# Storing new keys and values in pieces, with each later write waiting for its own store

## The chip, the cores and the metric

The kernel runs on the 8 cores of one Trainium2 chip. The same program runs on each core on its own part of the data; the cores don't exchange anything during the run. The time is the device time of one execution in microseconds (us), that of the slowest core. A program's own time and the time of one profiled execution are both used below; the second is the one whose rows are shown.

## The reference

One inference step of a two-layer decoder, for a prompt of 512 tokens and 8 sampled tokens (one per core), model width 1024, FFN width 2816, 16 heads of 64. The first layer mixes tokens by stick-breaking attention, the second by a causal convolution module. What matters here is the first layer's attention and its outputs:

```python
for i in range(DEPTH):
    x = x + 0.5 * swiglu(rmsnorm(x), ffn1...)
    h = rmsnorm(x)
    if i == 0:                                   # attention
        q, k, v = (h @ w_qkv) split; q, k = rmsnorm(q), rmsnorm(k)
        x = x + sb_attend(q, k, v, bias) @ w_o   # sampled token: keys and values of the cache too
        new_k, new_v = k, v                      # outputs of the step
    else:
        x = x + conv_module(h)                   # 31 taps, LayerNorm, silu
    x = x + 0.5 * swiglu(rmsnorm(x), ffn2...)
    x = x + sigmoid(rmsnorm(x) @ wg) * (p[i] @ wp)
```

All weights and activations are float32. The new keys and values of the prompt and of the sampled tokens are outputs, as are the final activations and the convolution's last inputs.

## The kernel before

**Work on a core.** Each core owns 64 prompt tokens and one sampled token. The first FFN and the keys and values are computed for all 516 token columns on every core; from the queries on, only the core's active 96 columns are computed (64 own ones, 30 before them for the convolution, the sampled one and one of padding).

**Weights.** They stream in as 170 units of 1 MB (128 partitions x 2048 float32), in the order of use, each by one DMA that SyncE issues (`raw(u)`). Every unit is split in two on the way: ScalarE rounds it to w_hi (`hi`), VectorE subtracts to get w_lo (`lo`), and TensorE makes three matmuls where one would be exact (hi x hi, lo x hi, hi x lo). A place of the raw ring is free for the next unit when `lo` of its unit is done; w_hi and w_lo have three places each, freed when TensorE has used a unit (`unit_used`). The raw ring has four places in w_raw. From the output projection to the end of the second active FFN, and again from the end of the convolution on, four more in w_more are added, so eight units can be on the way.

**Order.** Each engine's program is written out by hand; a table `SCHEDULE` interleaves the half tiles of keys and values with the attention of 16 heads. Keys end as `k_t` (normed by VectorE in `keys_normed`, counted by `k_ok`). Values are turned tile by tile by TensorE and copied by ScalarE into `v_tok` (`values_copied`, counted by `v_ok`), with the sampled token's column into `v_s` (`vs_ok`). Steps named `value_t` are those copies; the fifth of eight comes in step 26 of 32, the sixth in step 28, the last at the very end.

**Memory shared over time.** Stages reuse SBUF. The active FFN's `n_t`, `n_hi`, `n_lo` and `b_tok` lie on `k_t`. `b_hi` and `b_lo` lie on `v_tok`; of the core's own rows of `v_tok`, which are stored, only `b_lo` from its third block on takes memory. `v_s` is memory of its own.

**Stores and who waits for them.** After the whole schedule ScalarE issues three DMAs in a row: `out_k` (128 partitions, 8 tiles of 66 columns, so 1024 rows of 264 bytes), `out_v` (64 rows of 4 KB) and `out_vs` (4 KB in pieces of 32 bytes). The last two count into one semaphore, `v_out`. Two functions wait for `k_out` 16 and `v_out` 32 before their first write in the active stage: `gained` on VectorE (it makes `n_t`, lines 1473 to 1481) and `normed_block` on ScalarE (it makes `n_hi`, L1061). GpSimd waits for `v_out` 32 before it loads p, the convolution's state and its taps (L1743 to L1745).

**The active stage.** `projection(0)` uses 4 units; VectorE adds the result to the residual `x_tok` half by half (`x_added`, L1467), TensorE turns a half (`x_turned`), `gained` multiplies by the norm's gain, `normed_block` makes n_hi (ScalarE) and n_lo (VectorE, L1484), and the FFN's 33 units begin. In VectorE's program of the projection `gained` and `normed_block` stand ahead of one more `lo` and the residual's second half. `hidden_hi` and `hidden_lo` (L1502) split the FFN's hidden blocks into b_hi and b_lo. Then follow `ple` (5 units), a second FFN (33), the convolution (8), its projection (4), a third FFN (33) and `ple` (5).

Of the kernel before, what the change touches and what calls it, by code (L numbers as in the profile page):

```python
# [28 lines left out]
P = 128  # L29
D = 1024  # L30
KD = D // P
FF = 2816
KF = FF // P
SEQ = 512
OWN = SEQ // CORES
# [10 lines left out]
PG = 4  # L46
# [112 lines left out]
    32: (("out", 12), ("out", 13), ("turned", 15), ("value_t", 7), ("out", 14), ("out", 15), ("hi", 0), ("lo", 0),),  # L159
}  # L160
RINGED = ("sums", "later", "sample")


def schedule():
# [22 lines left out]
def finishes():  # L187
# [22 lines left out]
    for what, t in SCHEDULE:  # L210
        if what == "half" and t % 2:
            ends(t % 4 == 3, U_KEY + t // 4 + 1)
        elif what in RINGED:
            ends(False, 0)
# [6 lines left out]
for step in SCHEDULE:  # L221
    if step[0] in RINGED or step[0] == "half" and step[1] % 2:
        OUT_KV[KV[step[1] // 2] if step[0] == "half" else step] = OUT_Q + 1 + len(OUT_KV)
# [14 lines left out]
def build_program():  # L238
# [18 lines left out]
    out_k = dram("out_k", [P, KD, OWN + 2], kind="ExternalOutput")  # L257
    out_v = dram("out_v", [OWN, D], kind="ExternalOutput")
    out_vs = dram("out_vs", [P, KD], kind="ExternalOutput")
# [4 lines left out]
    with ctx:  # L264
# [3 lines left out]
        def sem(name):  # L268
            return ctx.enter_context(nc.semaphore(name))
# [19 lines left out]
        v_s = sb("v_s", [P, KD])  # L289
# [28 lines left out]
        k_t, = stage_memory(0, ("k_t", [P, KD, T], F32))  # L318
# [58 lines left out]
            "glu_ok", "g_mm", "g_ok", "gs_ok", "tp_pool", "tp_act", "tp_dve", "red_ok", "sum_mm", "ys_ok", "yz_ok",  # L377
            "yb_ok", "y_mm", "ln_ok", "ln_log", "yn_ok", "yn_mm", "c_ok", "c_hi_ok", "c_lo_ok"))

        conv_out, k_out, v_out, y_out = sem("conv_out"), sem("k_out"), sem("v_out"), sem("y_out")  # L380


        def halves(row):
# [62 lines left out]
        def flat(view):  # L446
            return view.rearrange("p a b -> p (a b)")
# [16 lines left out]
        @block.sync  # L464
        def _(sp):
            half = UNIT // 2
            sp.dma_start(raw(0)[:, 0:half], weights[0][:, 0:half]).then_inc(gates_in, 16)
            sp.wait_ge(gates_in, 16)
            sp.dma_start(raw(0)[:, half:], weights[0][:, half:]).then_inc(raw_in[0], 16)
            sp.wait_ge(x_in[1], 16)  # L470
            for u in range(1, UNITS):
                if u == MORE_FROM[0]:
                    sp.wait_ge(unit_used, U_OUT)
                if u == MORE_FROM[1]:
                    sp.wait_ge(red_ok, len(SUMMED))
                    sp.wait_ge(sum_mm, len(PE_SUMMED))
                if RAW_BEFORE[u] is not None:
                    split_wait(sp, RAW_BEFORE[u])
                sp.dma_start(raw(u), weights[u]).then_inc(raw_in[RAW_PLACE[u]], 16)
                if u == 1:  # L480
                    sp.dma_start(con[:, :], consts).then_inc(const_in, 16)
            for b in range(2):
                sp.wait_ge(x_ok, 12 + b + 1)
                sp.dma_start(out_y[:, b * NB:(b + 1) * NB], x_tok[:, b * NB:(b + 1) * NB]).then_inc(y_out, 16)
            sp.wait_ge(y_out, 32)
            sp.wait_ge(k_out, 16)
            sp.wait_ge(v_out, 32)


        @block.tensor  # L490
# [373 lines left out]
        def _(act):  # L864
# [106 lines left out]
            def values_copied(m):  # L971
                act.wait_ge(v_mm, m + 1)
                act.activation(v_tok[:, :, m * P:(m + 1) * P], ps[:, 7, :].rearrange("p (c f) -> p c f", c=PG),
                               ACT.Copy).then_inc(v_ok, 1)
                act.activation(v_s[:, m:m + 1], sq[:, m % 2, SEQ:SEQ + 1], ACT.Copy).then_inc(vs_ok, 1)
# [39 lines left out]
            def sample_hi():  # L1015
                wait_out(act, OUT_SAMPLE)
                act.activation(o_hi[:, :, QN:QN + 1], sample_out(), ACT.Copy).then_inc(os_ok, 1)

            act.wait_ge(bias_ok, 2)
            for what, n in SCHEDULE:  # L1020
                if what == "half":
                    if n % 2 and KV[n // 2][0] == "k":
                        key_squares(KV[n // 2][1])
                elif what == "hi":
                    hi()
                elif what == "query_t":
                    queries_copied()
                elif what == "sums" and n % 2:
                    if n > 1:
                        act.preload_act_table_set(LOG_EXP)  # L1030
                    key_factor(n - 1)
                    key_factor(n)
                    if n == 5:
                        sample_softplus()
                    if n == 7:
                        sample_weights()
                    act.preload_act_table_set(SIGMOIDS)
                elif what == "scores":
                    sigmoids(n)
                elif what == "turned":  # L1040
                    weights_copied(n)
                elif what == "out" and n % 2:
                    pair_hi(n // 2)
                elif what == "value_t":
                    values_copied(n)
                elif what == "sampled":
                    sample_hi()
            act.wait_ge(k_ok, KD)
            act.dma_start(out_k, k_t[:, :, SEQ - OWN:SEQ + 2]).then_inc(k_out, 16)
            act.wait_ge(v_ok, KD)  # L1050
            act.dma_start(out_v, v_tok[P - OWN:P, PG - 1, :]).then_inc(v_out, 16)
            act.wait_ge(vs_ok, KD)
            act.dma_start(out_vs, v_s[:, :]).then_inc(v_out, 16)


            def normed_block(n, b):
                act.wait_ge(n_t_ok, 2 * n + b + 1)
                if n == 0:
                    act.wait_ge(k_out, 16)
                    act.wait_ge(v_out, 32)  # L1060
                act.activation(n_hi[:, 4 * b:4 * b + 4, :], n_t[:, 4 * b:4 * b + 4, :], ACT.Copy).then_inc(n_hi_ok, 1)  # L1061

            def hidden_hi(i, j):
# [158 lines left out]
            def projection(event):  # L1222
                for n in range(3):
                    hi()
                normed_block(event, 0)
                bank()
                bank()

            projection(0)
            ffn(0)  # L1230
            ple(0)
            ffn(1)
# [7 lines left out]
        def _(dve):  # L1240
# [232 lines left out]
            def gained(n, b):  # L1473

                if n == 0:
                    dve.wait_ge(k_out, 16)
                    dve.wait_ge(v_out, 32)
                dve.wait_ge(n_mm, 2 * n + b + 1)
                dve.tensor_tensor(n_t[:, 4 * b:4 * b + 4, :], ps[:, 6 + b, 0:4 * A].rearrange("p (k a) -> p k a", k=4),
                                  gain_tile(ACTIVE_NORMS[n], b), ALU.mult).then_inc(n_t_ok, 1)  # L1480
# [17 lines left out]
            def hidden_lo(i, j):  # L1498
                n, width = 6 * i + j, 4 if j < 5 else 2
                dve.wait_ge(b_hi_ok, n + 1)  # L1500
                out = flat(b_lo[:, 4 * j:4 * j + width, :])
                dve.tensor_tensor(out, ps[:, 4 + n % 2, 0:width * A], flat(b_hi[:, 4 * j:4 * j + width, :]).bitcast(F32),  # L1502
                                  ALU.subtract).then_inc(b_lo_ok, 1)
# [171 lines left out]
        def _(pool):  # L1675
# [63 lines left out]


            pool.wait_ge(x_ok, 2)
            pool.wait_ge(v_out, 32)
            pool.dma_start(p_t[:, :, :], pt).then_inc(late_in, 16)  # L1743
            pool.dma_start(s_conv[:, :, 0:HALO], state).then_inc(late_in, 16)
            pool.dma_start(taps[:, :, :], taps_in).then_inc(late_in, 16)  # L1745
# [145 lines left out]
```

## Time and profile before

| | us |
|---|---|
| median of 3 runs | 1032.57 |
| lowest and highest of them | 1031.28, 1077.59 |
| span of the profiled execution, slowest core (core 0) | 1027.4 |
| spans of the eight cores | 1009.4 to 1027.4 |

The span runs from a core's first instruction to its last. Of the profiled execution no time but this span is given; what lies around it is taken as the median less the span, 1032.57 - 1027.4 = 5.2 us. Over the span TensorE's matmuls are busy for 948.5 us (92%), VectorE for 653.7 (64%), ScalarE for 489.8 (48%) and GpSimd for 113.2 (11%). Matmuls are pipelined and their ends are modelled, so a busy TensorE is not one at its peak. The weight queue moves 178.99 of the 187.69 MB. PE is TensorE, DVE VectorE, ACT ScalarE, POOL GpSimd, SP SyncE; a q behind an engine's name is its sequencer, for instance as it issues a DMA. The chain that ended last is followed back from the last instruction, at each step to what released it.

### The profile page before, as it was taken

The numbers are of one execution on the slowest core, as the hardware profiler recorded it, in microseconds if no ns is written. First come the engines' busy times: TensorE is split into PE (matmuls) and PEld (weight loads), VectorE is DVE, ScalarE is ACT, GpSimd is POOL, SyncE is SP. The second block draws the span as 40 slices with busy tenths as digits, with TensorE's granted clock in tenths as the row PEclk, the third lists the DMA queues.
The fourth block names the chain that finished last, engine by engine and source line by source line (L and its number), as shares of the span: only waits on it lengthen the run. The fifth ranks groups of instructions, "written<-read, shape, count | busy, mean of one in ns | idle before, by whom it ended". The sixth has DMA issues, their size and how long they took to land.

```text
span 1027.4 us, 15794 instructions; the slowest of 8 cores (1009.4 to 1027.4 us)
## 1 busy us (share of the span) xinstructions
PE 948.5 (92%) x6102; PEld 798.5 (78%) x6102; DVE 653.7 (64%) x527; ACT 489.8 (48%) x497; POOL 113.2 (11%) x66
## 2 busy tenths in 40 slices
PE   3999999999999999999998939999999987799997
PEld 3999999999999999888786726776667756566664
DVE  6634433344323456657656538999999999788886
ACT  3422212223112234354652418777787773577665
POOL 5000000000000017032224000000000045200000
PEclk9999999999999999999998969999999997799999
DMA  8532222322232222712311579999999981699993
GB/s 262 168 100 107 83 83 82 113 94 82 88 119 83 83 83 83 246 63 103 123 43 41 179 190 307 341 342 344 336 347 344 307 286 73 92 326 342 343 344 134
DMA packets 28889, 187.69 MB, mean 183 GB/s; under 512 B 4576, under 2 KB 4832, under 8 KB 7184
## 3 DMA queue, kind: packets, MB, share of 16 engines
q1 hardware_dynamic: 24992, 178.99, 52.4%
q0 software_dynamic: 1408, 4.89, 1.4%
q10 hardware_dynamic: 2416, 2.81, 1.0%
q8 instruction: 50, 0.82, 0.3%
q14 instruction: 23, 0.19, 0.1%
HBM read 185.50 MB, written 1.18 MB: 182 GB/s over the span
## 4 chain that ended last, share of the span: by engine, by line
PE 68%; DMA 14%; DVE 9%; issue 4%; ACT 3%; ACTq 1%; DVEq 0%; SPq 0%
PE ps L497 44%; PE ps L568 19%; DMA w_more<-weights 10%; DVE w_lo L1251 4%; DMA out_vs<-v_s 2%; ACT w_hi L876 2%; PE ps L638 2%; DMA x<-xt 1%; DVE sg_m L1366 1%; PE ps L659 1%; DVE taps_g L1601 1%; DVE y_raw L1606 1%; PE ps L598 1%; PE ps L649 1%; DVE taps_s L1593 0%
## 5 line engine op out<-in xcount | busy, mean ns | idle before, releaser
L1251 DVE TENSOR_TENSOR w_lo<-w_raw,w_hi 128x2048 fp32r<-128x2048 f32 x112 | 263.2, 2358 | 67.0 <-ACT w_hi L876 66.3
L876 ACT ACTIVATE w_hi<-w_raw 128x2048 fp32r<-128x2048 f32 x113 | 215.4, 1910 | 112.6 <-PE ps L497 74.2
L497 PE MATMUL ps<-h_hi,w_hi 128*128 128x258 f32 x960 | 199.4, 290 | 16.5 <-DVE h_lo L1257 14.7
L497 PE MATMUL ps<-h_lo,w_hi 128*128 128x258 f32 x960 | 196.0, 286 | 0.0
L497 PE MATMUL ps<-h_hi,w_lo 128*128 128x258 f32 x960 | 195.1, 285 | 0.0
L568 PE MATMUL ps<-w_hi,n_hi 128*96 128x512 f32 x328 | 134.1, 409 | 37.1 <-DVE n_lo L1484 22.0
L497 PEld LDWEIGHTS ps<-h_hi,w_hi 128*128 128x128 f32 x960 | 151.0, 192 | 20.2 <-issue 19.8
L497 PEld LDWEIGHTS ps<-h_lo,w_hi 128*128 128x128 f32 x960 | 151.9, 193 | 0.0
L497 PEld LDWEIGHTS ps<-h_hi,w_lo 128*128 128x128 f32 x960 | 150.8, 192 | 0.0
L1251 DVE TENSOR_TENSOR w_lo<-w_more,w_hi 128x2048 fp32r<-128x2048 f32 x56 | 127.2, 2287 | 18.4 <-ACT w_hi L876 18.0
L568 PE MATMUL ps<-w_hi,n_lo 128*96 128x512 f32 x328 | 131.7, 401 | 0.0
L568 PE MATMUL ps<-w_lo,n_hi 128*96 128x512 f32 x328 | 130.9, 399 | 0.0
L876 ACT ACTIVATE w_hi<-w_more 128x2048 fp32r<-128x2048 f32 x56 | 107.1, 1915 | 37.6 <-PE ps L568 19.2
L568 PEld LDWEIGHTS ps<-w_hi,n_hi 128*96 128x96 f32 x328 | 54.1, 165 | 67.3 <-issue 46.4
L1305 DVE TENSOR_TENSOR ur<-ps,r_bc 128x516 f32<-128x516 f32 x22 | 15.3, 695 | 91.9 <-PE ps L497 91.9
L568 PEld LDWEIGHTS ps<-w_lo,n_hi 128*96 128x96 f32 x328 | 54.4, 166 | 24.1
L497 PE MATMUL ps<-a_lo,w_hi 128*128 128x258 f32 x352 | 71.1, 283 | 0.0
L497 PE MATMUL ps<-a_hi,w_hi 128*128 128x258 f32 x352 | 71.1, 283 | 0.0
L497 PE MATMUL ps<-a_hi,w_lo 128*128 128x258 f32 x352 | 71.0, 283 | 0.0
L568 PEld LDWEIGHTS ps<-w_hi,n_lo 128*96 128x96 f32 x328 | 54.2, 165 | 20.2
L936 ACT ACTIVATE a_hi<-prod 128x516 fp32r<-128x516 f32 x22 | 14.0, 636 | 113.0 <-DVE prod L1310 113.0
L497 PEld LDWEIGHTS ps<-a_lo,w_hi 128*128 128x128 f32 x352 | 54.8, 190 | 0.0
(205 smaller groups left out, 1148.1 us busy)
## 6 DMA issues: line engine op xcount, KB each, us to landing
w_raw<-weights SPq DMA_DIRECT2D x113, 1024.0 KB, 8.2
w_more<-weights SPq DMA_DIRECT2D x56, 1024.0 KB, 13.8
x<-xt ACTq DMA_DIRECT2D x4, 516.0 KB, 10.6
w_raw<-weights SPq DMA_DIRECT2D x2, 512.0 KB, 7.5
out_y<-x_tok SPq DMA_DIRECT2D x2, 192.0 KB, 2.1
con<-consts SPq DMA_DIRECT2D x1, 320.0 KB, 8.8
out_k<-k_t ACTq DMA_DIRECT2D x1, 264.0 KB, 25.7
out_v<-v_tok ACTq DMA_DIRECT2D x1, 256.0 KB, 25.2
```

The source lines that it names most:

```text
L497: ins = pe.matmul(ps[:, s + b, 0:HALF], wt[:, u % SPLIT, w], mv[:, k, b * HALF:(b + 1) * HALF], start=first and n == 0, stop=last and n == 2)
L568: ins = pe.matmul(out, st[:, k, :], wt[:, u % SPLIT, w0:w0 + width], start=first and n == 0, stop=last and n == 2)
L598: ins = pe.matmul(ps[:, banks_of(o) + b, 0:HALF], head_ones, prod[:, m % 2, b * HALF:(b + 1) * HALF], start=True, stop=True)
L638: pe.matmul(ps[0:QN, 4 + h % 2, :], q_t[r, hp, 0:QN], k_t[r, hp, 0:SEQ], start=True, stop=False)
L649: ins = pe.transpose(ps[:, 6, c * QN:(c + 1) * QN], sg_p[0:QN, h % 3, c * P:(c + 1) * P], ident[0:QN, 0:QN])
L659: ins = pe.matmul(ps[r, 7, 0:QN], v_tok[:, c, h * HD:(h + 1) * HD], a_t[:, h % 2, c, :], start=c == 0, stop=c == PG - 1)
L876: act.activation(w_hi[:, u % SPLIT, :], raw(u), ACT.Copy).then_inc(split_hi, 1)
L936: act.activation(a_hi[:, f, :], prod[:, q % 2, :], ACT.Copy).then_inc(a_hi_ok, 1)
L1251: dve.tensor_tensor(w_lo[:, u % SPLIT, :], raw(u), w_hi[:, u % SPLIT, :].bitcast(F32), ALU.subtract).then_inc(split_lo, 1)
L1305: dve.tensor_tensor(halves(ur[:, :]), slot(o + 1), halves(r_bc[:, :]), ALU.mult).then_inc(evac, 1)
L1366: dve.tensor_tensor_scan(row, row, zero_row, 1.0, ALU.mult, ALU.max).then_inc(scan_ok, 1)
L1601: dve.tensor_tensor(taps_g[:, TAP_SLOT[k], :, :], windows(k), tap_cols(k, k + 1).broadcast_to([P, OWN, TAPS]), ALU.mult).then_inc(tp_dve, 1)
```

## The change

The keys' store is issued behind the fifth value copy in place of the end of the schedule, and the values' store is cut in two: the first six tiles (768 of 1024 columns) behind the sixth copy, the last two at the end. The store of v_s gets a semaphore of its own and moves behind `projection(0)` on ScalarE. `gained` and `normed_block` wait for the keys' store only, GpSimd for no store at all, and VectorE waits for both pieces of the values in the second `hidden_lo`. SyncE waits for the new semaphore at the end of the kernel. No arithmetic changes.

```diff
--- before.py
+++ after.py
@@ -159,6 +159,7 @@
     32: (("out", 12), ("out", 13), ("turned", 15), ("value_t", 7), ("out", 14), ("out", 15), ("hi", 0), ("lo", 0),),
 }
 RINGED = ("sums", "later", "sample")
+KEYS_STORED, EARLY_VALUES = 4, 6
 
 
 def schedule():
@@ -377,7 +378,7 @@
             "glu_ok", "g_mm", "g_ok", "gs_ok", "tp_pool", "tp_act", "tp_dve", "red_ok", "sum_mm", "ys_ok", "yz_ok",
             "yb_ok", "y_mm", "ln_ok", "ln_log", "yn_ok", "yn_mm", "c_ok", "c_hi_ok", "c_lo_ok"))
 
-        conv_out, k_out, v_out, y_out = sem("conv_out"), sem("k_out"), sem("v_out"), sem("y_out")
+        conv_out, k_out, v_out, vs_out, y_out = (sem(n) for n in ("conv_out", "k_out", "v_out", "vs_out", "y_out"))
 
 
         def halves(row):
@@ -485,6 +486,7 @@
             sp.wait_ge(y_out, 32)
             sp.wait_ge(k_out, 16)
             sp.wait_ge(v_out, 32)
+            sp.wait_ge(vs_out, 16)
 
 
         @block.tensor
@@ -1016,6 +1018,10 @@
                 wait_out(act, OUT_SAMPLE)
                 act.activation(o_hi[:, :, QN:QN + 1], sample_out(), ACT.Copy).then_inc(os_ok, 1)
 
+            def values_stored(first, last):
+                c = slice(first * P, last * P)
+                act.dma_start(out_v[:, c], v_tok[P - OWN:P, PG - 1, c]).then_inc(v_out, 16)
+
             act.wait_ge(bias_ok, 2)
             for what, n in SCHEDULE:
                 if what == "half":
@@ -1043,21 +1049,22 @@
                     pair_hi(n // 2)
                 elif what == "value_t":
                     values_copied(n)
+                    if n == KEYS_STORED:
+                        act.wait_ge(k_ok, KD)
+                        act.dma_start(out_k, k_t[:, :, SEQ - OWN:SEQ + 2]).then_inc(k_out, 16)
+                    if n == EARLY_VALUES - 1:
+                        act.wait_ge(v_ok, EARLY_VALUES)
+                        values_stored(0, EARLY_VALUES)
                 elif what == "sampled":
                     sample_hi()
-            act.wait_ge(k_ok, KD)
-            act.dma_start(out_k, k_t[:, :, SEQ - OWN:SEQ + 2]).then_inc(k_out, 16)
             act.wait_ge(v_ok, KD)
-            act.dma_start(out_v, v_tok[P - OWN:P, PG - 1, :]).then_inc(v_out, 16)
-            act.wait_ge(vs_ok, KD)
-            act.dma_start(out_vs, v_s[:, :]).then_inc(v_out, 16)
+            values_stored(EARLY_VALUES, KD)
 
 
             def normed_block(n, b):
                 act.wait_ge(n_t_ok, 2 * n + b + 1)
                 if n == 0:
                     act.wait_ge(k_out, 16)
-                    act.wait_ge(v_out, 32)
                 act.activation(n_hi[:, 4 * b:4 * b + 4, :], n_t[:, 4 * b:4 * b + 4, :], ACT.Copy).then_inc(n_hi_ok, 1)
 
             def hidden_hi(i, j):
@@ -1227,6 +1234,8 @@
                 bank()
 
             projection(0)
+            act.wait_ge(vs_ok, KD)
+            act.dma_start(out_vs, v_s[:, :]).then_inc(vs_out, 16)
             ffn(0)
             ple(0)
             ffn(1)
@@ -1474,7 +1483,6 @@
 
                 if n == 0:
                     dve.wait_ge(k_out, 16)
-                    dve.wait_ge(v_out, 32)
                 dve.wait_ge(n_mm, 2 * n + b + 1)
                 dve.tensor_tensor(n_t[:, 4 * b:4 * b + 4, :], ps[:, 6 + b, 0:4 * A].rearrange("p (k a) -> p k a", k=4),
                                   gain_tile(ACTIVE_NORMS[n], b), ALU.mult).then_inc(n_t_ok, 1)
@@ -1498,6 +1506,8 @@
             def hidden_lo(i, j):
                 n, width = 6 * i + j, 4 if j < 5 else 2
                 dve.wait_ge(b_hi_ok, n + 1)
+                if n == 1:
+                    dve.wait_ge(v_out, 32)
                 out = flat(b_lo[:, 4 * j:4 * j + width, :])
                 dve.tensor_tensor(out, ps[:, 4 + n % 2, 0:width * A], flat(b_hi[:, 4 * j:4 * j + width, :]).bitcast(F32),
                                   ALU.subtract).then_inc(b_lo_ok, 1)
@@ -1739,7 +1749,6 @@
 
 
             pool.wait_ge(x_ok, 2)
-            pool.wait_ge(v_out, 32)
             pool.dma_start(p_t[:, :, :], pt).then_inc(late_in, 16)
             pool.dma_start(s_conv[:, :, 0:HALO], state).then_inc(late_in, 16)
             pool.dma_start(taps[:, :, :], taps_in).then_inc(late_in, 16)
```

## Rows read from the trace of the kernel before

**Rows 1.** Cores: span and mean granted clock of the slowest.
```profile
core 0: 1027.4 us, clock 0.969
```

**Rows 2.** The chain that ended last, in order of time: start, length, what.
```profile
584.13 24.58 DMA out_vs<-v_s
...
610.97 6.92 PE ps L568 x18
...
643.45 11.10 PE ps L568 x48
```

**Rows 3.** Waits, 575 to 622: engine, line, releaser, us, times, longest.
```profile
DVE n_t L1479 <- DMA out_vs<-v_s: 14.7, 1, 14.7
```

**Rows 4.** Timeline, 572 to 622, all engines: start, length, instruction, idle before.
```profile
582.54 0.65 ACTq L1049 DMA_DIRECT2D out_k<-k_t  x1
...
584.13 1.32 ACTq L1053 DMA_DIRECT2D out_vs<-v_s  x1
...
586.29 1.92 ACT L876 ACTIVATE w_hi<-w_raw 128x2048 fp32r<-128x2048 f32 x1 [1.91 <-PE ps L568]
...
591.91 2.27 DVE L1251 TENSOR_TENSOR w_lo<-w_raw,w_hi 128x2048 fp32r<-128x2048 f32 x1
...
594.93 0.40 PE L568 MATMUL ps<-w_lo,o_hi 128*96 128x512 f32 x1
...
610.26 0.56 DVE L1484 TENSOR_TENSOR n_lo<-n_t,n_hi 128x384 fp32r<-128x384 f32 x1 [0.83 <-ACT n_hi L1061]
```

**Rows 5.** DMA issues: KB each, us from issue to landing.
```profile
out_k<-k_t ACTq DMA_DIRECT2D x1, 264.0 KB, 25.7
out_v<-v_tok ACTq DMA_DIRECT2D x1, 256.0 KB, 25.2
```

**Rows 6.** Windows: us, busy by engine, granted clock, DMA share, GB/s.
```profile
584.00:595.00 11.00, 10.72 (x50) 7.26 (x48) 8.06 (x5) 6.13 (x4) 0.00 (x0) 1.00 1.00 288
595.00:609.00 14.00, 0.33 (x2) 0.00 (x0) 0.12 (x1) 0.00 (x0) 0.00 (x0) 0.66 0.83 233
609.00:617.00 8.00, 6.03 (x15) 4.09 (x16) 6.67 (x6) 2.85 (x3) 2.70 (x4) 0.53 0.34 86
620.00:640.00 20.00, 19.41 (x87) 13.29 (x86) 16.88 (x14) 18.06 (x15) 0.00 (x0) 1.00 0.97 314
643.00:683.00 40.00, 40.00 (x185) 28.29 (x184) 35.94 (x23) 30.45 (x22) 0.00 (x0) 1.00 1.00 340
900.00:1000.00 100.00, 94.44 (x415) 63.23 (x414) 82.56 (x55) 70.84 (x51) 0.00 (x0) 1.00 1.00 339
```

**Rows 7.** Timeline of ScalarE, 540 to 563.
```profile
542.23 0.68 ACT L986 ACTIVATE sg_m<-ps,minus_bias 94x512 f32<-94x512 f32 x1 [0.56 <-PE ps L639]
...
562.11 0.48 ACT L997 ACTIVATE a_t<-ps 128x376 f32<-128x376 f32 x1 [5.76 <-PE ps L659]
```

**Rows 8.** Timeline of VectorE, 609 to 640.
```profile
614.33 2.27 DVE L1251 TENSOR_TENSOR w_lo<-w_more,w_hi 128x2048 fp32r<-128x2048 f32 x1
618.49 2.29 DVE L1251 TENSOR_TENSOR w_lo<-w_more,w_hi 128x2048 fp32r<-128x2048 f32 x1 [1.89 <-ACT w_hi L876]
...
622.85 4.49 DVE L1251 TENSOR_TENSOR w_lo<-w_more,w_hi 128x2048 fp32r<-128x2048 f32 x2
```

**Rows 9.** Timeline of VectorE, 536 to 584.
```profile
549.49 3.40 DVE L1366 TENSOR_TENSOR_SCAN sg_m<-sg_m,zero 94x512 f32<-94x512 f32 x1
```

**Rows 10.** Instructions on w_raw, 796 to 804.5: count, first and last start.
```profile
L479 SPq DMA_DIRECT2D w_raw<-weights x4: 327/328/328, 796.3 to 804.3; - x4
...
DMA to landing us min/median/max: 16.1/16.5/16.8
```

**Rows 11.** Timeline of ScalarE, 811 to 823.
```profile
822.41 1.92 ACT L876 ACTIVATE w_hi<-w_raw 128x2048 fp32r<-128x2048 f32 x1 [0.86 <-PE ps L568]
```

**Rows 12.** Waits of ScalarE, 880 to 1015.
```profile
ACT w_hi L876 <- DMA w_more<-weights: 18.4, 16, 3.1
```

**Rows 13.** Timeline of VectorE, 640 to 652.
```profile
644.75 0.55 DVE L1502 TENSOR_TENSOR b_lo<-ps,b_hi 128x384 fp32r<-128x384 f32 x1
```

## The prediction

> **What bounds the kernel now.** I began with the cores, to know whose time counts: core 0 is the slowest, and its 1027.4 us are the span that is profiled [rows 1]. The median of the three runs shown, 1032.57 us, lies 5.2 us above that span; I carry these 5.2 us unchanged and subtract what the change saves inside the span.
>
> Next the chain that ended last, in order of time. Nearly all of it is matmuls, but between attention and the first active FFN there is one piece of 24.6 us that is a DMA: the store of v_s, 4 KB [rows 2]. The view of waits says who sits there: VectorE's first n_t multiply, 14.7 us [rows 3]. The timeline gives the picture around it [rows 4]. ScalarE issues the keys at 582.5, the values just behind and v_s at 584.1. The output projection runs on beside them; its last matmul starts at 594.9. VectorE's last useful work, a weight split, ends at 591.91 + 2.27 = 594.2. Then nothing moves until the store lands at 584.13 + 24.58 = 608.7: n_t shares memory with the keys, and `gained` waits for both store semaphores. Behind that one wait stand the rest of VectorE's queue (the next weight split, the second half of the residual), ScalarE's n_hi, and TensorE, whose next matmul starts at 610.97 [rows 2].
>
> Why does a 4 KB store take 24.6 us? Keys and values took 25.7 and 25.2 us [rows 5], so the three landed within a microsecond of each other, at about 608.2 to 608.7. The small one didn't cost its own bytes; it came after the 1024 key rows of 264 bytes, and these went through DMA engines that were fully busy with the weight prefetch (share 1.00 from 584 to 595) [rows 6].
>
> **The change, part by part.** *Removed: the wait.* The keys are final long before the end of the schedule. They now leave ScalarE's queue right after the fifth value tile, ahead of the sigmoid that starts at 542.23 [rows 7]. Even with the longest landing of a store here, 25.7 us [rows 5], they would be out at about 568, before 594.2. So `gained` no longer waits, and it can start when VectorE is free, at 594.2: that saves the 14.7 us which the profile names [rows 3].
>
> *Removed with it: a cold TensorE.* After its idle time TensorE ran at a granted clock of 0.53 in 609 to 617, nearly all of it the lower level, 1.2 GHz [rows 6]: its first 18 matmuls took 6.92 us, where 48 take 11.10 us later, thus 4.16 for 18 [rows 2]. With 1 us of idle in place of 15.6 the clock should stay, which is worth up to 2.76 us. But VectorE must keep up. In that stretch it was almost full: between n_lo (610.26) and the pair of splits at 622.85 its longest idle time was 1.89 us, waiting for ScalarE's split, which itself waited for the slow TensorE [rows 4, 8]. Only those 1.89 us can be squeezed. I take 1.9, not 2.8.
>
> Engines alone: 14.7 + 1.9 = 16.6 us earlier from the fifth FFN unit on.
>
> *Added: two early issues on ScalarE.* An issue took 0.65 us for the keys and 1.32 at most [rows 4]. The keys' issue delays the sigmoid of 542.23, whose scan VectorE starts at 549.49 only [rows 7, 9]; the cover is some 5 us, and if it were gone the price is 0.65. The six value tiles are issued in ScalarE's idle time of 5.76 us before 562.11 [rows 7]. Both waits ahead of them (all keys normalised, six tiles copied) are already met in ScalarE's own order or by VectorE's work of 10 us before, so nothing queues behind them. Cost: 0, bound 0.65 + 1.32 = 2.0.
>
> *Moved: the last store pieces.* At 582.5 one issue replaces three, ahead of the split of 586.29, which waits for TensorE anyway [rows 4]: 0. The issue of v_s now comes behind the first n_hi, ahead of the split of the third FFN unit on ScalarE; 1.32 us there. VectorE turned to that unit at 614.33, 4.1 us after the start of n_lo at 610.26 [rows 4, 8], because it splits the unit before and adds the residual first. ScalarE, done with n_hi when n_lo starts, would need 1.32 + 1.92 = 3.2 us: hidden by 0.8 us, bound 1.3 if that cover fails. GpSimd's loads of p, state and taps keep their place behind the residual, lose only the wait for the values, and move with it.
>
> *Where the stall goes: the weights.* This decides how much survives. Weights land in a ring of eight 1 MB units and the prefetch used the stall to fill it. Without the stall, is the DMA late next? Up to the convolution the weights arrived earlier than needed, but with ever less to spare: the unit issued at 804.3 took 16.8 us, so it was there at 821.1, and its split started at 822.41 [rows 10, 11]; 1.3 us of reserve. So the engines can start 16.6 us earlier for all the units of two FFNs only if the DMA delivers earlier too. It can, by the time it wasted around the stall. Full rate is 340 GB/s (643 to 683) [rows 6]. It moved 288 in 11 us, 233 in 14, 86 in 8 and 314 in 20 [rows 6]. Missing: 11 x 52 + 14 x 107 + 8 x 254 + 20 x 26 = 4622 KB, or 13.6 us at 340. The reasons for the loss go away: the key rows leave in a quiet time, and the splits that free ring places no longer wait for the store. With the reserve, 13.6 + 1.3 = 14.9 us.
>
> The Trainium skill speaks of a higher supply: "HBM Reference", section "Specifications (TRN2)", gives about 358 GB/s for each core of a pair when both stream. By that the ring would never run dry and the saving would be the engines' 16.6 us; the trace shows 340 and 339 in the long stretches [rows 6], so I do not use it.
>
> So the saving lies between 14.9 (the DMA binds late in the second FFN) and 16.6 (it never does). I take 15.5, nearer to the lower end, because in that stretch the share was 1.00 and the reserve really shrank.
>
> *After the FFNs.* The convolution follows its inputs and shifts along. The last FFN waits for weights (ScalarE's splits wait 18.4 us in 16 times for one of the two rings alone) [rows 12], but its stream begins when the convolution lets go of its memory, so it begins earlier by the same amount, and nothing is given back. Cores that stalled for less gain less; core 0 sets the time.
>
> Sum: 1032.6 - 15.5 = **1017 us**, 1.5% less, where about 2% is what a measurement of this kernel tells from no change. The saving's bounds of 14.9 and 16.6 give 1016 to 1017.7; one uncovered issue of each kind (2.0 and 1.3, less likely) reaches to 1021, and a clock saving of 2.8 to 1015. The forecast's own range is 1015 to 1020.
>
> **Rivals.** *The weights bind for real.* If the streams of the cores, now closer together in time, get less than 340 GB/s, the ring runs dry early and part of the stall comes back as small waits of ScalarE's splits for DMA. For it: share 1.00 and a reserve of 1.3 us [rows 6, 10, 11]. Against: the stream keeps 339 even over the last 100 us. Some 70 units arrive between the stall and the convolution, 1049 KB at 340 GB/s or 3.08 us each; 2% less is 70 x 3.08 x 0.02 = 4.3 us, 3% is 6.5. Saving 9 to 13 us, 1020 to 1024.
>
> *More than the stall comes back.* If the clock and VectorE give the full 2.8, and the DMA keeps pace at the skill's figure, 17.5; another 3 us could come from the last stream, if the cores get less in each other's way. 1010 to 1015; over 2% (below 1012) is a small part of that.
>
> *It doesn't do what it says.* Were the keys' store still open at 594.2, `gained` would wait as before: 1032.6. It would need 52 us from its issue, twice the 25.7 of the trace [rows 5].
>
> *Slower: the new wait of VectorE.* Before the second b_lo VectorE now waits for both value pieces, and all weight splits stand behind it. The second b_lo started at 644.75 [rows 13], so at about 628 in the new order. The last piece is issued at about 582.6 and shares the engines with a prefetch that never pauses now. Up to 45 us of landing cost nothing; each further one stops the whole pipeline. The kernel is slower than before from a landing of 45 + 15.5 = 61 us; at 80 us it would take 1032.6 + 19 = 1052. Against it: 64 rows of 1 KB with nothing ahead of them in their queue, where the values, behind the key rows, took 25.2 [rows 5].
>
> **How the numbers follow.** Forecast (1015 to 1020): 0.70. Weights bind: 0.16. More comes back: 0.08. No effect: 0.04. Slower through the new wait: 0.02. The predicted time is the forecast's 1017. The range takes in the forecast, the weights' rival and most of the larger saving: 1012 to 1024. Faster by over 2% is the lower part of the larger saving and a tail of the forecast: 0.08. Slower by over 2% is half the last rival: 0.01. The rest, 0.91, is within 2%.
>
> **What would show it.** In the changed kernel: no DMA piece between attention and FFN in the chain; the first n_t about 0.1 us behind the split that ends near 594; the granted clock near 1 from 595 to 620; the first FFN's 48-matmul pieces 16 to 17 us earlier; the unit ahead of the convolution with a reserve near 0, perhaps the first ScalarE waits for a weight DMA there; the start of the last weight stream near 864 instead of 879. I am wrong if n_t starts early but the last stream doesn't (then the DMA ate it), if n_t still waits for a store, or if the last stream runs at another rate than 339 GB/s.

## The result and the profile after

The changed kernel takes 1014.98 us (median of 4 runs, 1013.81 to 1016.48), where the kernel before took 1031.92 beside it: a ratio of 0.986, 95% interval 0.9841 to 0.9879. One of the four runs before (1077.59 us) was in a slower state of the chip, which the median takes in and the ratio leaves out, so the ratio isn't the quotient of the two medians. Repeated in a later sitting it gave 0.9876 (0.9855 to 0.9897), 1014.15 against 1027.22. So it saves 12.7 to 14.4 us by the ratios, where 15.5 was forecast; the forecast time was 1017.

The profiled execution has a span of 1014.2 us, and its slowest core is now core 3. Against [rows 1] that is 13.2 us less, but of two different cores, and so are the rows compared in this section: core 0 before, core 3 now. To compare stages I count from VectorE's last split of the projection: it ended at 594.2 before [rows 4] and ends at 593.7 here, so 0.5 us of every difference below belongs to what came earlier.

```profile
core 0: 1009.7 us, clock 0.981
...
core 3: 1014.2 us, clock 0.975
```

**The stores.** The DMA issues (KB, us to landing), which answer to [rows 5]: the same keys, issued at 540.58 where it was 582.54, take 5.9 us where they took 25.7. The late pieces, beside the weights, take 7.9 and 8.3.

```profile
out_k<-k_t ACTq DMA_DIRECT2D x1, 264.0 KB, 5.9
out_v<-v_tok ACTq DMA_DIRECT2D x1, 192.0 KB, 3.6
...
out_v<-v_tok ACTq DMA_DIRECT2D x1, 64.0 KB, 7.9
...
out_vs<-v_s ACTq DMA_DIRECT2D x1, 4.0 KB, 8.3
```

**The stall.** VectorE's timeline at the place of [rows 4]: n_t starts as the split ahead of it ends, with no idle time in brackets; n_lo follows 1.3 us later. The 14.7 us of [rows 3] are gone.

```profile
591.40 2.27 DVE L1260 TENSOR_TENSOR w_lo<-w_raw,w_hi 128x2048 fp32r<-128x2048 f32 x1
593.59 0.55 DVE L1487 TENSOR_TENSOR n_t<-ps,vec 128x384 f32<-128x384 f32 x1
594.92 0.56 DVE L1492 TENSOR_TENSOR n_lo<-n_t,n_hi 128x384 fp32r<-128x384 f32 x1 [0.78 <-ACT n_hi L1068]
```

The chain in order of time, as in [rows 2]: between the projection and the FFN there are now only pieces of ScalarE, VectorE and TensorE. The 48-matmul piece that began at 643.45 begins at 625.59, 17.9 us earlier.

```profile
582.67 3.02 PE ps L570 x12
...
594.29 0.53 ACT n_hi L1068
...
608.01 11.32 PE ps L570 x48
...
625.59 11.10 PE ps L570 x48
```

**The clock and the stream.** The same windows as in [rows 6] (us, busy by engine, granted clock, DMA share, GB/s). The clock stays at 1.00 where it fell to 0.66 and 0.53. The DMA moves 323 and 343 GB/s where it moved 233 and 86. From there to 780 its share stays at 1.00 and its rate is the old 340.

```profile
584.00:595.00 11.00, 10.54 (x48) 6.89 (x46) 8.59 (x7) 6.36 (x5) 0.00 (x0) 1.00 0.97 302
595.00:609.00 14.00, 12.64 (x57) 8.63 (x57) 13.16 (x12) 9.64 (x6) 2.84 (x4) 1.00 1.01 323
609.00:617.00 8.00, 8.00 (x36) 5.62 (x35) 6.16 (x5) 7.85 (x9) 0.00 (x0) 1.00 1.00 343
620.00:640.00 20.00, 20.00 (x93) 14.14 (x92) 18.14 (x13) 15.30 (x13) 0.00 (x0) 1.00 0.99 340
643.00:683.00 40.00, 40.00 (x184) 28.20 (x183) 36.47 (x24) 29.86 (x22) 0.00 (x0) 1.00 1.00 340
900.00:1000.00 100.00, 95.78 (x421) 64.01 (x419) 84.59 (x58) 73.56 (x55) 0.00 (x0) 1.00 0.97 333
```

**What takes some of it back.** The waits of ScalarE from 600 to 840 (us, times, longest) now hold two lines of the weights' DMA; before there was none in this stretch.

```profile
ACT w_hi L878 <- DMA w_raw<-weights: 8.6, 8, 2.4
...
ACT w_hi L878 <- DMA w_more<-weights: 5.9, 6, 1.8
```

The four units that answer to [rows 10] are issued from 778.9 to 787.7 and take 19.3 to 21.1 us to land, so the last is there at 808.9; its split, which answers to [rows 11], starts at 809.01 and had been waiting for it. The reserve of 1.3 us is used up, on all eight cores: none is left on any, where it was 0.9 to 3.1 us.

```profile
L480 SPq DMA_DIRECT2D w_raw<-weights x4: 328/328/328, 778.9 to 787.7; - x4
...
DMA to landing us min/median/max: 19.3/20.4/21.1
```

```profile
809.01 1.91 ACT L878 ACTIVATE w_hi<-w_raw 128x2048 fp32r<-128x2048 f32 x1 [1.00 <-DMA w_raw<-weights]
```

The last weight stream (SyncE's timeline) starts at 865.27, against 879.2 before: 13.9 us earlier, of which 13.4 are the change's. At the FFN's 48-matmul piece it had been 17.9 - 0.5 = 17.4. So 4.0 us were lost between 626 and 865.

```profile
865.27 2.33 SPq L480 DMA_DIRECT2D w_more<-weights  x4
```

The new wait cost nothing: the second b_lo follows the weight split ahead of it with no idle time in brackets. The last value piece was issued at 582.0 and landed 7.9 us later, 37 us before it.

```profile
626.89 0.55 DVE L1512 TENSOR_TENSOR b_lo<-ps,b_hi 128x384 fp32r<-128x384 f32 x1
```

### The profile page after: what moved, and what is told of

Its sections match the earlier page's. It is cut to its first block, busy times and chain, and to the rows that moved or that the text cites. A ratio compares the mean times of both kernels' runs of the same rounds, so it can differ in the third digit from the quotient of the medians.

```text
span 1014.2 us, 15793 instructions; the slowest of 8 cores (1005.0 to 1014.2 us)
## 1 busy us (share of the span) xinstructions
PE 947.2 (93%) x6102; PEld 796.7 (79%) x6102; DVE 654.4 (65%) x527; ACT 490.3 (48%) x497; POOL 115.9 (11%) x66
## 4 chain that ended last, share of the span: by engine, by line
PE 63%; DMA 16%; DVE 11%; issue 5%; ACT 4%; DVEq 0%; ACTq 0%; SPq 0%
PE ps L499 44%; PE ps L570 13%; DMA w_more<-weights 10%; DMA w_raw<-weights 6%; DVE w_lo L1260 5%; ACT w_hi L878 3%; PE ps L640 2%; DVE sg_m L1375 1%; PE ps L661 1%; DVE taps_g L1611 1%; DVE y_raw L1616 1%; PE ps L600 1%; PE ps L651 1%; DVE taps_s L1603 0%; DVE stats L1271 0%
## 5 line engine op out<-in xcount | busy, mean ns | idle before, releaser
L499 PE MATMUL ps<-h_hi,w_hi 128*128 128x258 f32 x960 | 199.3, 289 | 16.2 <-DVE h_lo L1266 14.4
L570 PE MATMUL ps<-w_hi,n_hi 128*96 128x512 f32 x328 | 133.9, 408 | 22.3 <-DVE w_lo L1260 13.6
L1314 DVE TENSOR_TENSOR ur<-ps,r_bc 128x516 f32<-128x516 f32 x22 | 15.3, 695 | 91.9 <-PE ps L499 91.9
L570 PE MATMUL ps<-w_hi,b_hi 128*96 128x512 f32 x132 | 52.9, 401 | 2.5 <-DVE w_lo L1260 2.4
```

The lines of the kernel that those rows point to most:

```text
L499: ins = pe.matmul(ps[:, s + b, 0:HALF], wt[:, u % SPLIT, w], mv[:, k, b * HALF:(b + 1) * HALF], start=first and n == 0, stop=last and n == 2)
L570: ins = pe.matmul(out, st[:, k, :], wt[:, u % SPLIT, w0:w0 + width], start=first and n == 0, stop=last and n == 2)
L1314: dve.tensor_tensor(halves(ur[:, :]), slot(o + 1), halves(r_bc[:, :]), ALU.mult).then_inc(evac, 1)
```

## The experiments

Theories: **A**, the 1024 key rows beside the weight stream are the stall, and their earlier issue is the whole change. **B**, the values' split and the loosened waits carry a good part. **C**, bytes or the units queued ahead, not rows, set the landing. **D**, the weight stream takes back part of what the engines gain. **E**, it doesn't.

### Which part of the change counts

The keys' store alone, in the kernel before:

```diff
                 elif what == "value_t":
                     values_copied(n)
+                    if n == 4:
+                        act.wait_ge(k_ok, KD)
+                        act.dma_start(out_k, k_t[:, :, SEQ - OWN:SEQ + 2]).then_inc(k_out, 16)
...
-            act.wait_ge(k_ok, KD)
-            act.dma_start(out_k, k_t[:, :, SEQ - OWN:SEQ + 2]).then_inc(k_out, 16)
```

> The kernel before with one edit: the keys' store is issued behind the fifth value copy. Values and v_s stay at the end and every wait stays as it was. Theory A (the 1024 short key rows are what held the three stores up): without them values and v_s land 8 to 9 us after their issue, near 592, just before VectorE is free; no stall, ratio to before 0.984 to 0.990. Theory B (each store is slow because the engines are full of weights, so the values' store had to be moved and its waits loosened too): values or v_s land after 600, a stall of 6 us or more stays, ratio 0.992 to 0.998.

Measured: 0.9877 (0.9856 to 0.9898), what the whole change gave. The stores at the end, with no key rows ahead of them, landed in 8.3 and 11.1 us on the slowest core, and on every core n_t came at most 0.8 us later after the splits than in the changed kernel:

```profile
out_v<-v_tok ACTq DMA_DIRECT2D x1, 256.0 KB, 8.3
...
out_vs<-v_s ACTq DMA_DIRECT2D x1, 4.0 KB, 11.1
```

Everything but the keys: the changed kernel with their store put back to the end.

```diff
                     values_copied(n)
-                    if n == KEYS_STORED:
-                        act.wait_ge(k_ok, KD)
-                        act.dma_start(out_k, k_t[:, :, SEQ - OWN:SEQ + 2]).then_inc(k_out, 16)
...
+            act.wait_ge(k_ok, KD)
+            act.dma_start(out_k, k_t[:, :, SEQ - OWN:SEQ + 2]).then_inc(k_out, 16)
             act.wait_ge(v_ok, KD)
             values_stored(EARLY_VALUES, KD)
```

> The changed kernel with the keys' store put back to the end of the schedule; values in two pieces, v_s late, waits loosened as in the change. Theory A: the keys land at about 608 as before and VectorE waits for them, ratio 0.997 to 1.002. Theory B: the early values and the loosened waits carry a good part, ratio 0.990 to 0.995.

Measured: 0.9989 (0.9977 to 1.0002). VectorE's waits name the keys, with the length of before:

```profile
DVE n_t L1486 <- DMA out_k<-k_t: 14.8, 1, 14.8
```

The values in one piece, the rest as changed:

```diff
-                    if n == EARLY_VALUES - 1:
-                        act.wait_ge(v_ok, EARLY_VALUES)
-                        values_stored(0, EARLY_VALUES)
...
-            values_stored(EARLY_VALUES, KD)
+            values_stored(0, KD)
```

(The two waits for both pieces wait for one.)

> The changed kernel with the values stored in one piece at the end of the schedule. Theory A: 64 rows of 4 KB land within some 12 us, long before the second b_lo at about 626; nothing changes against the changed kernel, ratio to before 0.984 to 0.988. Theory B: the whole store beside the weights holds up VectorE at the second b_lo, or costs the weight stream, ratio 0.988 to 0.992.

Measured: 0.9871 (0.9846 to 0.9897), the same as the change. The whole store landed in 8.9 us.

A stands, B falls: within the intervals the keys' issue is worth everything, and the values' split and late waits nothing.

### Why the store was slow

The kernel before, with as many bytes in long rows:

```diff
-            act.dma_start(out_k, k_t[:, :, SEQ - OWN:SEQ + 2]).then_inc(k_out, 16)
+            act.dma_start(out_k.rearrange("p k a -> p (k a)"), k_t[:, :, :].rearrange("p k a -> p (k a)")[:, 0:KD * (OWN + 2)]).then_inc(k_out, 16)
```

> The kernel before, with the same number of bytes of k_t stored as 128 rows of 2112 bytes in place of 1024 of 264 (other columns of k_t than the reference's, so the stored keys are wrong ones); place and waits unchanged. Theory A (number of rows): keys, values and v_s land within 15 us of their issue, the stall of 14.7 us shrinks to 0 to 4 us, ratio 0.985 to 0.991. Theory C (bytes, or the weight units queued ahead): landing stays near 25 us, ratio 0.998 to 1.002.

Measured: 0.9906 (0.9886 to 0.9927). The DMA issues show the keys at 10.2 us and v_s, issued last, at 15.3; the wait of VectorE is 4.9 (on the eight cores: 9.2 to 10.2, 14.1 to 15.3 and 3.3 to 4.9):

```profile
out_k<-k_t ACTq DMA_DIRECT2D x1, 264.0 KB, 10.2
out_v<-v_tok ACTq DMA_DIRECT2D x1, 256.0 KB, 11.9
...
out_vs<-v_s ACTq DMA_DIRECT2D x1, 4.0 KB, 15.3
```

```profile
DVE n_t L1479 <- DMA out_vs<-v_s: 4.9, 1, 4.9
```

C's bytes fall as the reason: with the same bytes and the same weights ahead, the landing went from 25.7 to 10.2 us. A's expected 0 to 4 us of stall was a little short.

The DMA packets in the traces show how the rows were held up. On core 0 of the kernel before, 602 key rows and 540 weight packets of 8 KB started between 588 and 604: about one row to a weight packet, though a row has a thirtieth of its bytes. By then VectorE, which frees the weights' places, had stood still since 594; the weights ran out near 605, and the last 414 rows started between 604 and 606. With long rows it is about one to one again (128 rows beside 148 weight packets on core 1). So in these two runs the number of rows counts, not their length. What C said of the weight units has a part in it too: the end came when they ran out. On cores 5 and 7 before, the rows went faster, 3.6 and 2.6 to a weight packet, and their stalls were 7.5 and 10.1 us; why isn't shown. Rows aren't all of it either: the late pieces of the change, of 64 rows and of 128 pieces of 32 bytes, still took 7.9 and 8.3 us beside the weights.

### The clock

The kernel before, with TensorE busy during the stall:

```diff
             projection(U_OUT, o_hi, o_lo, heads_ready, 0)
+            for n in range(15):
+                pe.matmul(ps[:, 4, :], ones, con[:, 0:NB], start=True, stop=True)
```

> The kernel before, with 15 matmuls of no use (128x512 float32) on TensorE behind the output projection, so that it is busy during most of the stall; stores and waits as before. If the clock's part of the saving is real: granted clock near 1 from 609 to 617, the first FFN's later units 1.9 (as the prediction had it) to 2.8 us (the whole loss) earlier, ratio 0.997 to 0.998. If VectorE sets that stretch anyway: no gain, ratio 1.000.

Measured: 0.9994 (0.9982 to 1.0006), no gain in the time. The stretch itself did get faster. On cores 0 to 3, where the added matmuls reached to within 2.3 us of the FFN, it took 38.4 to 38.5 us from the first n_t to the split of the fifteenth FFN unit, against 39.9 to 40.9 before; in the changed kernel it is 38.3 or 38.4 on all cores. The window on core 0 (granted clock 1.00 in place of 0.53):

```profile
609.00:617.00 8.00, 8.00 (x39) 5.59 (x38) 7.78 (x8) 4.29 (x3) 2.84 (x4) 1.00 0.65 166
```

On core 7 the added work ended 2.6 us before the FFN, the clock fell to 0.79 in that window, and the stretch took 39.9. So the clock's part is 1.6 to 2.5 us, and it is all that the changed kernel gains in this stretch. It didn't reach the end. The stores kept the weights back as before, and on core 0 ScalarE's splits now waited for them ahead of the convolution (3.0 us in 3 times, none before):

```profile
ACT w_hi L878 <- DMA w_raw<-weights: 3.0, 3, 1.2
```

These waits cost little: from the split of the fifteenth FFN unit to that of the third convolution unit cores 0 to 3 took 172.7 to 173.1 us, against 172.6 before. More went in the last stream, which took these cores 134.7 to 135.5 us to its last split, against 133.3 to 134.6. And the slowest core was core 7, whose clock had not been kept up. This run alone doesn't part these reasons. A run that joins it with lighter weights was to do that (the last one below).

### What the weights take back

One eighth of the bytes of 68 units (from the eleventh of the active stage on) not loaded, first in the kernel before, then in the changed one:

```diff
-                sp.dma_start(raw(u), weights[u]).then_inc(raw_in[RAW_PLACE[u]], 16)
+                w = UNIT - 256 if U_OUT + 10 <= u < U_CONV + 3 else UNIT
+                sp.dma_start(raw(u)[:, 0:w], weights[u][:, 0:w]).then_inc(raw_in[RAW_PLACE[u]], 16)
```

> The kernel before, with one eighth of the bytes of 68 weight units (from the tenth of the active stage to the third of the convolution) not loaded; the splits and matmuls read what an earlier unit left there, so the results are wrong. Engines bound this stretch before, so theory D (weights bind only in the changed kernel) and theory E (they never do) both give a ratio of 0.998 to 1.000, and a reserve of a weight unit ahead of the convolution above 5 us in place of 1.3.

Measured: 1.0005 (0.9987 to 1.0024), and the third convolution unit lay ready 9.5 to 12.0 us ahead of its split on all cores: before, the weights did not bind there.

> The changed kernel with the same bytes left out as in the run before it. Theory D (the weight stream takes back part of what the engines gain, late in the second FFN): no waits of ScalarE's splits for weights before the convolution, the last weight stream starts some 17 us earlier than in the kernel before, ratio to before 0.981 to 0.984, 2 to 4 us better than the changed kernel. Theory E (the engines' saving is all there is): the same as the changed kernel, 0.986.

Measured: 0.9865 (0.9846 to 0.9885), 1013.38 us. The mechanism of D is there, its size in the time can't be told from the scatter. From the split of the fifteenth FFN unit to that of the third convolution unit every core took 172.6 us, the same in both light kernels and in the kernel before: the engines' own pace. In the changed kernel it was 172.9 to 177.1, 174.7 in the mean of eight cores, so the weights take 0.3 to 4.5 us. ScalarE's list of waits from 600 to 850 has no DMA line any more; its first two lines:

```profile
ACT w_hi L879 <- PE ps L571: 26.7, 39, 1.9
ACT g_t L1162 <- PE ps L849: 19.6, 3, 18.0
```

But the time was no clear 2 to 4 us better than the changed kernel's 0.9876 to 0.986. D gave 0.981 to 0.984, and that is a miss.

A further place in the ring (the attention's page buffer) in the changed kernel:

```diff
...
         if u in MORE_FROM:
-            ring = list(range(RAW, RAW + MORE)) + ring
+            ring = list(range(RAW, RAW + MORE)) + ([PAGE_PLACE] if u == MORE_FROM[0] else []) + ring
         if u == MORE_TO:
-            ring = [p for p in ring if p < RAW]
+            ring = [p for p in ring if p < RAW or p == PAGE_PLACE]
...
```

> The changed kernel with a further place in the raw ring of weights: the 8 KB per partition of the attention's page buffer, which nothing uses after attention, serve as a ninth place in the FFNs, a fifth in the convolution and again a ninth at the end. Theory D: one unit of 3 us more is on its way when the DMA begins to bind, so the convolution starts up to 3 us earlier, and one unit fewer is left for the last stream, another 3 us: ratio to before 0.980 to 0.984. Theory E: the first part doesn't come, 0.983 to 0.986.

Measured: 0.9882 (0.9862 to 0.9901): nothing gained; both theories expected more. The likely reason: the stream was already without a pause (share 1.00 from 626 to 780 in the changed kernel), so a place more only made it queue longer. And the place didn't help the last stream, since the first unit that had to wait for the convolution's memory was still the same one.

### A version that starts the stream earlier

So places must be there while the DMA is idle. The changed kernel once more, and one with three such units:

```diff
...
+        if u == U_OUT + 6:
+            ring = [PAGE_PLACE] + ring
+        if u == U_COUT + 5:
+            ring = list(LATE_PLACES) + ring
...
-            ring = list(range(RAW, RAW + MORE)) + ring
+            ring = list(range(RAW, RAW + MORE)) + [p for p in ring if p not in LATE_PLACES]
...
-            ring = [p for p in ring if p < RAW]
+            ring = [p for p in ring if p < RAW or p == PAGE_PLACE]
...
-MORE_FROM, MORE_TO = (U_OUT + 6, U_COUT + 4), U_CONV
+MORE_FROM, MORE_TO = (U_OUT + 7, U_COUT + 7), U_CONV
...
+        w_late, = stage_memory(R_H + MORE * UNIT * 4, ("w_late", [P, 2, UNIT], F32))
...
+                if u == U_OUT + 6:
+                    wait_out(sp, OUT_SAMPLE)
+                if u == U_COUT + 5:
+                    sp.wait_ge(unit_used, U_CONV)
```

> The changed kernel once more, on the same chip and beside the same runs of the kernel before as the two runs that follow it. All theories: ratio 0.984 to 0.988.

> The changed kernel with three more places for raw weights, in memory that is idle at the time: the attention's page buffer takes the seventh unit of the active stage before the last unit of attention is done and stays in the ring, and the memory of b_hi and b_lo takes two units while the convolution runs, so that three units of the last stream are there when it starts. Theory D (the weight stream, not the number of places, sets the end of the second FFN and the whole last FFN; what counts is when the DMA may start): up to 3 us earlier at the convolution and 3 units of 3 us less in the last stream, ratio to before 0.974 to 0.979, thus 7 to 11 us better than the changed kernel. Theory E (the last FFN is bound by the engines as soon as its first weights are there): 2 to 4 us better than the changed kernel, 0.982 to 0.985.

Measured: the changed kernel 0.9876 (0.9855 to 0.9897), the new one **0.9792 (0.9774 to 0.9809)**, 1006.5 us, 7.7 us less than the changed one beside it. SyncE's timeline shows the two late places filled at 844, while the rest still waits for the convolution until 866:

```profile
844.05 0.86 SPq L495 DMA_DIRECT2D w_late<-weights  x2
866.16 5.74 SPq L495 DMA_DIRECT2D w_more<-weights  x4
```

The gain came in the last stream alone. From the split of the sixth active unit to the third of the convolution it took 213.9 us in the mean of the cores, against 214.3 in the changed kernel: the unit issued 3 us earlier at 574.5 bought nothing there. E is out, and D is right for the last FFN of the changed kernel; D's first part didn't come. But with three units ahead the weights no longer bind there. ScalarE's waits behind the convolution hold no line of the weights' DMA any more on the slowest core, where two lines made up 28.7 us in the changed kernel. The largest line then and now:

```profile
ACT w_hi L878 <- DMA w_more<-weights: 18.7, 16, 2.9
```

```profile
ACT w_hi L893 <- PE ps L585: 21.2, 24, 4.4
```

And every core took 109.1 to 109.3 us from the split of the last FFN's first unit to the last split, against 116.4 to 119.9 in the changed kernel. This is the engines' pace, so a fourth unit fetched early should gain little more; no run tried it.

### Clock and weights together

The kernel before, with TensorE kept busy through the stall and the lighter weights (their edit as above):

```diff
-                sp.dma_start(raw(u), weights[u]).then_inc(raw_in[RAW_PLACE[u]], 16)
+                w = UNIT - 256 if U_OUT + 10 <= u < U_CONV + 3 else UNIT
+                sp.dma_start(raw(u)[:, 0:w], weights[u][:, 0:w]).then_inc(raw_in[RAW_PLACE[u]], 16)
...
             projection(U_OUT, o_hi, o_lo, heads_ready, 0)
+            for n in range(18):
+                pe.matmul(ps[:, 4, :], ones, con[:, 0:NB], start=True, stop=True)
```

> The kernel before with TensorE kept busy in the stall by 18 matmuls of no use, and with one eighth of the bytes of the 68 weight units left out as in the two light runs (results wrong for that reason). The busy TensorE alone gave 0.9994. If the weights took its 2.5 us back: ratio to before 0.9965 to 0.9985, the convolution's weights without waits, the last stream 2 to 3 us earlier. If the clock's gain is lost elsewhere: 0.9990 to 1.0010.

Measured: 0.9990 (0.9980 to 1.0000), at the edge of the second expectation and reaching into the first, so it settles nothing. The 18 added matmuls were too many: on all cores the fifteenth FFN unit was split 54.2 us after the sixth active unit, whatever the stall had been (9.7 to 14.0 us on these cores), because TensorE was still busy with them (no idle time ahead of the FFN's first matmul on any core). How much of the clock's 1.6 to 2.5 us reaches the end without the weights stays open.

## Why the prediction was right, and where it was off

The direction, the place and the order of size were right: measured 12.7 to 14.4 us by the ratios, forecast 15.5, time 1015 in the range of 1012 to 1024. That the time came out 2 us below the forecast although less was saved is luck of the base: the sum set out from 1032.57 us, a median of three runs, where 1014.98 / 0.986 = 1029.4 us is what the ratio puts for the kernel before.

- *The wait, 14.7 us.* Right, and by the mechanism named: the keys land long before, and n_t starts as VectorE comes free.
- *Why the store was slow.* Right in the main (rows beside weights, not bytes). That about one row went for each weight packet until the weights ran out, and that the late pieces still took some 8 us there, was not in the prediction.
- *The clock, 1.9 us.* Too small. From n_lo to the 48-matmul piece it took 643.45 - 610.26 = 33.2 us before [rows 2, 4] and takes 625.59 - 594.92 = 30.7 now, thus 2.5. The failed step is "Only those 1.89 us can be squeezed". All 2.5 are the clock's, as the run with TensorE kept busy shows (38.4 to 38.5 us for its stretch, 38.3 or 38.4 in the changed kernel), and VectorE's other idle time shrank too. Its first wait behind the pair of splits, before and after:

```profile
631.02 2.29 DVE L1251 TENSOR_TENSOR w_lo<-w_raw,w_hi 128x2048 fp32r<-128x2048 f32 x1 [1.47 <-ACT w_hi L876]
```

```profile
613.15 2.29 DVE L1260 TENSOR_TENSOR w_lo<-w_raw,w_hi 128x2048 fp32r<-128x2048 f32 x1 [0.99 <-ACT w_hi L878]
```

- *The added and moved issues, 0.* Right, as far as the traces resolve it: VectorE's last split of the projection, which stands behind all of the early issues, ends at 593.2 before and 592.0 now in the mean of eight cores, not later, though it varies by some 7 us from core to core. The new wait of VectorE was met 37 us ahead.
- *The weights.* The step is the one that decided, and by the traces even its lower bound was too high. 13.6 us of supply and 1.3 of reserve gave 14.9; I took 15.5. The last stream started 13.4 us earlier on the slowest core, 14.8 on core 0, and 13.0 in the mean of eight. The term that was mis-sized is the supply: it counted on 340 GB/s from 584 on, and the changed kernel moved 302 and 323 until 609. The same sum over its windows leaves 11 x 38 + 14 x 17 - 8 x 3 = 632 KB missing, an estimated 1.9 us, and 13.6 - 1.9 + 1.3 = 13.0. The rival "the weights bind for real" was there in part: reserve at zero, waits of ScalarE for weights of up to 2.4 us each, 0.3 to 4.5 us in all.
- *After the FFNs, nothing given back.* Nearly: 13.4 us at the start of the last stream, 12.7 at the end.
- *The DMA's rate.* The changed kernel's windows show 340 and 333 GB/s with a DMA share near 1.00. The Trainium skill's figure of about 358 GB/s per core ("HBM Reference", "Specifications (TRN2)") would have let the ring keep up and given the engines' 16.6; the measurement decides against it here.

## What to carry to other kernels

A small store is only small when the DMA engines have time: issue one of many short rows while the weights are not streaming, and look at what its semaphore holds up. A stall also fills buffers; when it is removed, ask from which moment the transfers behind it can start, since a stream that never pauses gives the engines only as much as it starts earlier. Then look for memory that is idle while the DMA is: here three units fetched early were worth 7.7 us, until the engines set the pace, and a deeper ring that was only filled later nothing.

## What the runs showed of the hardware

The same 264 KB from 1024 rows landed in 5.9 us with few other transfers and in 25.7 beside a full weight stream, and in 10.2 beside it as 128 long rows; beside the weights about one row went for each weight packet of 8 KB. The stores were issued by ScalarE and the weights by SyncE. The Trainium skill says that DMAs of these engines all run on the same 16 DMA engines and interleave ("DMA: Bandwidth & Descriptors", "Issuing engines are not separate DMA queues"); these runs agree.

A core's last stream was faster when its neighbour was out of step. In the kernel before, cores 4 and 5 started it 13.6 us apart and took 127.5 and 129.5 us to the last split; with all but the keys changed, cores 2 and 3 started 15.6 apart and took 129.8 and 126.7. The other cores of these two runs took 131.9 to 136.5. In the changed kernel the starts lie within 8.1 us and the streams took 133.0 to 136.0. (Starts are counted from each core's own first instruction.) Eleven traces, all but those of the long rows and of the early last stream, bear it out: of their 44 pairs (cores 0 and 1, 2 and 3, and so on) the eleven that started less than 2.5 us apart took 133.9 to 136.2 us in the mean of the two, the seven that were more than 6 us apart 128.2 to 132.6. The Trainium skill says that the two cores of a pair share one HBM domain ("HBM Reference", "Specifications (TRN2)"); these starts and durations agree, though no run here set the step between two cores on purpose. It may be a reason why a change that removes unequal stalls gives the slow cores a little less than the stall.
